# A hybrid decoder layer on one core: transposes and a sum of squares placed among the matmuls of the head's products

## Chip, core and metric

The kernel runs on one core of one Trainium2 chip. The metric is the device time of one execution in microseconds. It computes a whole layer in float32, in six stages one after another, each a block of its own with all engines joined at its end. The change touches stage 2 alone.

## What is computed

The part of the reference that stage 2 covers, for 1088 tokens (1024 of the prompt, 8 sequences of 8 sample tokens):

```python
b_gate, c_gate, h_conv, q, k, v, g, z, u_a, u_b = _split_cols(h @ w_in)
pre = c_gate * h_conv                      # causal convolution over 3 tokens
y_a = (b_gate * conv) @ w_out_conv
log_a = log_sigmoid(z @ w_gk + b_gk) / GATE_NORMALIZER
o, S = _gla_chunked(q * DK_HEAD ** -0.5, k, v, log_a, gla_state)   # chunks of 64
# in a chunk, with b = cumsum(log_a):
#   scores = causal((q e^b) (k e^-b)^T);  o = (q e^b) S + scores v
#   S_new  = e^(b_end) S + (k e^(b_end - b))^T v
o = _rmsnorm(o, gla_norm_w)                # over the 256 columns of a head
y_b = (o * silu(g)) @ w_out_gla
```

There are 4 heads, with 128 columns of q and k and 256 of v and g each. The routed experts of later stages fill the second half of the run and are the same in both kernels.

## The kernel before

**Layout.** All activations of stage 2 lie transposed: 128 features on the partitions, 1088 tokens along them. The normed input is kept as two fp32r parts, high and low (`hx`). A product of 128 output features (`split_product`, L477) is 72 matmuls: 8 slices of the contraction, times three terms (high by high, high by low, low by high), times three pieces of tokens (384, 384, 320). It accumulates in one of two PSUM tiles, `acc[0]` and `acc[1]`; product n uses `acc[n % 2]`.

**Loop over the heads** (L639 on TensorE, and one like it on each engine). A head has products 0 to 13. Product 0 is the gate's, a small one from z (L667 to L671). Products 1 to 12 take units 0 to 11 of the weights: q, k, the two halves of v, the two halves of g, and then twice the three of the convolution (C, h, B). Product 13 (L734 to L740) multiplies the squares of the head's output by a matrix of ones, which sums them over the features. So it isn't a product with weights. It is 6 matmuls of plain float32, which the trace shows as 12 records. Before a product, `claim` (L640) waits until its PSUM tile is free, and `unit` (L643) also until the weights are split.

**Weights.** SyncE loads a unit into `wr` (L616 to L619) once the last user of that buffer is split. ScalarE makes the high part (`weights`, L760) and VectorE the low part (L850). Each engine does this for unit n after product n. GpSimd fills rows of the buffer `y_d` with zeros (L595), once a head, after it has stored the gated output `og` of the head before (L602).

**Transposes.** The chunk recurrence needs the decayed k and the two halves of v with the tokens on the partitions. `turn` (L654) makes three groups of three transposes; each group goes to one bank, `side[0]` or `side[1]` in turn, and VectorE copies it out (`kend_groups` L882, `v_groups` L895). A group waits until the one two before it is copied. The decayed k is turned between products 4 and 5, the first half of v between 5 and 6, the second half between 6 and 7. VectorE runs, in program order: copies of k, split of unit 6, `out_gate(0)` (waits for product 5 and for ScalarE's sigmoid of it), copies of the first half of v, split of unit 7, `out_gate(1)`, copies of the second half, and `S` set to zero (L921).

**Recurrence.** The order of work of products 7 to 12 is written out by `head_order` (L457): 29 steps of the recurrence stand among their matmuls, one after each twelfth, from matmul 23 of product 7 on (matmuls are counted from 0). The first is a "score" step, which waits for the last copy and for `S` (L688, L689). The last four update the states of the sample sequences, in product 12. ScalarE copies the outputs into `oT` (L813); the last of these copies belongs to the step after matmul 23 of product 12.

**End of a head.** VectorE splits unit 13 and multiplies product 12 into `yc` (L982). ScalarE waits for this (L814), issues the store of `yc`, squares `oT` into `t1` and `t2` (L818), and takes the root of product 13 into `t1` (L821). VectorE inverts it (L986) and makes `og` (L988, L989). Then ScalarE may read the next head's product 0 (L766 to L768), and the chain of the gate begins: three functions on ScalarE, a scan on VectorE (L855, L857), the exponentials (L775 to L778), and q times its decay (L867), which frees the PSUM tile that product 3 needs.

Of the kernel before, what the change touches and what calls it, by code (L numbers as in the profile page):

```python
# [22 lines left out]
ALU = mybir.AluOpType  # L23
# [37 lines left out]
def tok(t):  # L61

    return (t * P, P) if t < NT else (TP, TS)
# [393 lines left out]
def head_order():  # L457

    steps = [(kind, t) for t in range(NT) for kind in ("score", "first", "second")]
    steps += [("score", NT), ("sample", 0), ("sample", 1), ("sample", 2), ("sample", 3)]  # L460
    events, n = [], 0
    for b in range(6):
        for m in range(NMM):
            events.append(("mm", b, m))
            if m % 12 == 11 and m > 12 and n < len(steps):
                events.append(("gla", n, steps[n]))
                n += 1
        events.append(("block", b, None))
    assert n == len(steps)
    return events, len(steps)  # L470


TERMS = ((0, 0), (0, 1), (1, 0))
NMM = KD * len(TERMS) * len(PIECES)

# [9 lines left out]
def stage2(g):  # L485
# [4 lines left out]
    PROD0 = 5  # L490
    NBL = 14
    hx = g.hx
    og, yc = g.hT[:, 0:2, :], g.hT[:, 2:4, :]
    with ExitStack() as st:
# [11 lines left out]
        t2 = sb("t2", [P, T + 18])  # L506
        oT = sb("oT", [P, 2, T])
        kendT = sb("kendT", [P, NT + 1, DK])
        km = sb("km", [TS, NB, DK])
# [35 lines left out]
        km_ready = sem("km_ready")  # L545
        osq_ready = sem("osq_ready")
        og_done = sem("og_done")
# [79 lines left out]
        def _(pe):  # L627
# [11 lines left out]
            with pe.Fori(0, HEADS) as h:  # L639
                def claim(n):  # L640
                    pe.wait_ge(free[n % 2], h * (NBL // 2) + (n // 2 + 1))

# [4 lines left out]

                def product(n):
                    unit(n)
                    for m in range(NMM):  # L650
                        mm = split_product(nc, g.acc[n % 2], ws[(n - 1) % 2], hx, m)
                    mm.then_inc(prod, 1)

                def turn(r, src, groups):  # L654

                    for q in range(groups):
                        if r + q < 2:
                            pe.wait_ge(o_copied, h * (NT + 1) + 1)
                            pe.wait_ge(gla_v, h * NSTEP + 1)
                        else:  # L660
                            pe.wait_ge(side_free, h * 9 + (r + q))
                        for t in range(3 * q, 3 * q + 3):
                            s, n = tok(t)
                            mm = nc.tensor.transpose(g.side[(r + q) % 2][0:n, (t % 3) * P:(t % 3 + 1) * P], src[:, s:s + n], g.ident[:])
                        mm.then_inc(side_done, 1)

# [5 lines left out]
                for n in range(1, 5):  # L672
                    product(n)
                pe.wait_ge(free[0], h * 7 + 3)
                turn(0, oT[:, 1, :], 3)
                product(5)
                pe.wait_ge(free[1], h * 7 + 3)
                turn(3, t1, 3)
                product(6)
                pe.wait_ge(free[0], h * 7 + 4)  # L680
                turn(6, t2, 3)

# [40 lines left out]
                for kind, x, y in events:  # L723
                    if kind == "gla":
                        gla_step(x, *y)
                    elif kind == "mm":
# [4 lines left out]
                        if y == NMM - 1:  # L731
                            mm.then_inc(prod, 1)

                claim(13)  # L734
                for e in range(2):
                    pe.wait_ge(osq_ready, h * 2 + e + 1)
                    for i, (s, n) in enumerate(PIECES):
                        mm = nc.tensor.matmul(g.acc[1][:, i, 0:n], g.ones[:], (t1, t2)[e][:, s:s + n],
                                              start=(e == 0), stop=(e == 1))
                mm.then_inc(prod, 1)  # L740

        @blk.scalar
        def _(act):
# [10 lines left out]
            with act.Fori(0, HEADS) as h:  # L754
                ch.loop(h, 2)

                def product(n):
                    act.wait_ge(prod, h * NBL + (PROD0 + n + 1))

# [5 lines left out]
                product(0)  # L765
                act.wait_ge(og_done, h + 1)  # L766
                for d, s in zip(flat2(t2[:, 0:T]), slot2(g.acc[0])):
                    x = nc.scalar.activation(d, s, ACT.Identity, bias=g.vec[:, bass.ds(h + V_BGK, 1)])  # L768
                x.then_inc(free[0], 1)
                act.wait_ge(free[0], h * (NBL // 2) + 2)  # L770
                ch.step(nc.scalar.activation(t1[:, 0:T], t2[:, 0:T], ACT.Abs))
# [27 lines left out]
                for kind, x, y in events:  # L799
                    if kind == "block":  # L800
                        n = 7 + x
                        product(n)
                        weights(n + 1)
                        if x % 3 == 0:
                            for d, s in zip(flat2(yc[:, x // 3, :]), slot2(g.acc[n % 2])):
                                i = nc.scalar.activation(d, s, ACT.Copy)
                            i.then_inc(free[n % 2], 1)
                    if kind == "gla" and (y[0] == "second" or y == ("sample", 0)):
                        t = y[1] if y[0] == "second" else NT
                        s, n = tok(t)  # L810
                        act.wait_ge(gla_mm, h * NSTEP + x + 1)
                        src = g.side[1][:, 0:2 * P].rearrange("p (e c) -> p e c", e=2)[:, :, 0:n]
                        nc.scalar.activation(oT[:, :, s:s + n], src, ACT.Copy).then_inc(o_copied, 1)  # L813
                act.wait_ge(free[0], h * 7 + 8)  # L814
                act.dma_start(g.yc_d[bass.ds(h * 2, 2)].rearrange("k p t -> p k t"), yc).then_inc(yc_out, 16)
                act.wait_ge(o_copied, h * (NT + 1) + (NT + 2))
                for e in range(2):
                    nc.scalar.activation((t1, t2)[e][:, 0:T], oT[:, e, :], ACT.Square).then_inc(osq_ready, 1)  # L818
                product(13)
                for d, s in zip(flat2(t1[:, 0:T]), slot2(g.acc[1])):  # L820
                    x = nc.scalar.activation(d, s, ACT.Sqrt, scale=1.0 / DV, bias=g.eps[:])  # L821
                x.then_inc(free[1], 1)
                assert ch.n == ch.per

        @blk.vector
        def _(dve):
# [17 lines left out]
            with dve.Fori(0, HEADS) as h:  # L844
# [30 lines left out]
                x.then_inc(kd_ready, 1)  # L875
                for d, s, e in zip(flat2(oT[:, 1, :]), slot2(g.acc[0]), flat2(oT[:, 0, :])):
                    x = V.tensor_tensor(d, s, e, ALU.mult)
# [3 lines left out]

                def kend_groups():  # L882
                    for r in range(3):
                        dve.wait_ge(side_done, h * 9 + r + 1)
                        src = g.side[r % 2][:].rearrange("p (u v) -> p u v", u=4)
                        m = 3 if r < 2 else 2
                        x = V.tensor_copy(kendT[:, 3 * r:3 * r + m, :], src[:, 0:m, :])
                        if r == 2:
                            x = V.tensor_copy(kendT[0:TS, NT, :], src[0:TS, 2, :])
                        x.then_inc(side_free, 1)  # L890
                    dve.wait_ge(side_free, h * 9 + 4)
                    V.tensor_tensor(km[:], kendT[0:TS, NT:NT + 1, :].to_broadcast([TS, NB, DK]),
                                    seqm[:].unsqueeze(2).to_broadcast([TS, NB, DK]), ALU.mult).then_inc(km_ready, 1)

                def v_groups(e):  # L895
                    for q in range(3):
                        r = 3 + 3 * e + q
                        dve.wait_ge(side_done, h * 9 + r + 1)
                        src = g.side[r % 2][:].rearrange("p (u v) -> p u v", u=4)
                        m = 3 if q < 2 else 2  # L900
                        x = V.tensor_copy(v[:, 3 * q:3 * q + m, e * P:(e + 1) * P], src[:, 0:m, :])
                        if q == 2:
                            x = V.tensor_copy(v[0:TS, NT, e * P:(e + 1) * P], src[0:TS, 2, :])
                        x.then_inc(side_free, 1)

# [79 lines left out]
                dve.wait_ge(free[1], h * 7 + 8)  # L985
                ch.step(V.reciprocal(t1[:, 0:T], t1[:, 0:T]))  # L986
                for e in range(2):
                    ch.step(V.tensor_tensor(oT[:, e, :], oT[:, e, :], t1[:, 0:T], ALU.mult))  # L988
                    x = V.scalar_tensor_tensor(out=og[:, e, :], in0=oT[:, e, :], scalar=g.vec[:, V_GNW + e:V_GNW + e + 1], in1=og[:, e, :],  # L989
                                               op0=ALU.mult, op1=ALU.mult)  # L990
# [1062 lines left out]
```

## Time and profile before

| | |
|---|---|
| runs of the kernel before | 3037.09 us median of 3 (3035.71 to 3043.03) |
| profiled execution | 3035.94 us, of which its span is 3034.3 us |
| granted TensorE clock, mean | 0.914 of full speed |
| busy share: TensorE, VectorE, ScalarE, GpSimd | 84%, 45%, 32%, 11% |
| stage 2, from the first gate product to the end of the last head | about 180 to 1076 us |

The profiled execution lies 1.15 us under the median. A group of three matmuls of 384, 384 and 320 columns is one line of the timeline (x3). The end of such a line is modelled and runs over into the next line, so lengths of stretches are taken from start to start. The granted clock is 1.00 at 2.4 GHz and 0.50 at 1.2 GHz.

### The profile page before, as it was taken

Reading aid. Unit: us, or ns where it says so; the run is one execution under the profiler, and the core shown is the slowest. Engines: PE = TensorE matmul, PEld = TensorE weight load, DVE = VectorE, ACT = ScalarE, POOL = GpSimd, SP = SyncE. Lnnn points to the kernel's source line nnn. Section 1 sums busy time; section 2 is a strip of 40 time slices with the busy share of each in tenths; the row PEclk is TensorE's granted clock in tenths of the full one; section 3 lists DMA queues with packets and bytes.
Section 4 is the critical chain, followed back from the end, with each engine's and each line's share of the span. In section 5 each row is a group of like instructions: output and inputs, shape, how many; then the busy total and the mean of one; then the engine's idle time right before and its main releaser. Section 6 shows DMA issues by size and latency. Waiting matters only on the chain. (4 is left out here: it accounts for less than half of the span.)

```text
span 3034.3 us, 41777 instructions
## 1 busy us (share of the span) xinstructions
PE 2539.3 (84%) x13068; PEld 2163.6 (71%) x13069; DVE 1370.9 (45%) x1724; ACT 974.0 (32%) x1088; POOL 322.2 (11%) x289
## 2 busy tenths in 40 slices
PE   7788998988998959999996926999999899999700
PEld 3268888878888759999995613778777778888500
DVE  1232332342232231131326613776778766557378
ACT  0231131031121122221204001665667666556300
POOL 0000000000000000000000170111111111111055
PEclk9989999999899879999997957999999999999855
DMA  8541151151151131231223005988999988879297
GB/s 268 184 155 48 29 183 43 28 186 47 38 188 28 45 109 43 44 99 47 64 64 116 4 14 176 333 313 274 342 344 368 336 313 311 289 237 328 92 336 273
DMA packets 333603, 511.25 MB, mean 168 GB/s; under 512 B 15357, under 2 KB 261479, under 8 KB 333529
## 3 DMA queue, kind: packets, MB, share of 16 engines
q1 hardware_dynamic: 281336, 324.38, 33.7%
q0 software_dynamic: 36992, 129.95, 11.6%
q10 hardware_dynamic: 15200, 55.84, 5.0%
q8 instruction: 56, 0.92, 0.1%
q14 instruction: 19, 0.15, 0.0%
HBM read 392.52 MB, written 117.62 MB: 168 GB/s over the span
## 5 line engine op out<-in xcount | busy, mean ns | idle before, releaser
L1869 DVE TENSOR_TENSOR wgul<-raw,wguh 128x1536 fp32r<-128x1536 f32 (+1 forms) x192 | 296.6, 1578 | 96.4 <-ACT wguh L1793 92.6
L1793 ACT ACTIVATE wguh<-raw 128x1536 fp32r<-128x1536 f32 (+1 forms) x192 | 244.1, 1335 | 98.0 <-issue 52.9
L1694 POOL DMA_INDIRECT xg<-h_d,idx x98 | 144.3, 1473 | 855.7 <-PE acc L1715 807.6
L1720 PE MATMUL side<-wguh,xe1l 128*128 x392 | 163.9, 418 | 14.1 <-issue 11.2
L1720 PE MATMUL side<-wguh,xe0l 128*128 x392 | 164.0, 418 | 5.2 <-DVE wgul L1869 5.2
L1876 DVE TENSOR_TENSOR wdl<-rawd,wdh 128x2048 fp32r<-128x2048 f32 x64 | 146.6, 2290 | 28.7 <-ACT wdh L1799 27.5
L1722 PE MATMUL side<-wguh,xe1h 128*128 x392 | 155.6, 397 | 0.0
L1721 PE MATMUL side<-wgul,xe1h 128*128 x392 | 155.2, 396 | 0.0
L1722 PE MATMUL side<-wguh,xe0h 128*128 x392 | 155.1, 396 | 0.0
L1721 PE MATMUL side<-wgul,xe0h 128*128 x392 | 154.9, 395 | 0.0
L481 PE MATMUL acc<-h_hi,wu0hi 128*128 128x384 f32 (+1 forms) x576 | 134.6, 343 | 3.1 <-DVE wu0lo L852 3.1
L481 PE MATMUL acc<-h_hi,wu1hi 128*128 128x384 f32 (+1 forms) x576 | 136.4, 346 | 0.0
L481 PE MATMUL acc<-h_hi,wu1lo 128*128 128x384 f32 (+1 forms) x576 | 135.3, 344 | 0.0
L481 PE MATMUL acc<-h_lo,wu1hi 128*128 128x384 f32 (+1 forms) x576 | 133.3, 341 | 0.0
L481 PE MATMUL acc<-h_hi,wu0lo 128*128 128x384 f32 (+1 forms) x576 | 132.8, 339 | 0.0
L481 PE MATMUL acc<-h_lo,wu0hi 128*128 128x384 f32 (+1 forms) x576 | 132.2, 338 | 0.0
L1715 PE MATMUL acc<-ident,xg 128*128 128x128 f32 x784 | 104.1, 276 | 23.1 <-issue 11.9
L1799 ACT ACTIVATE wdh<-rawd 128x2048 fp32r<-128x2048 f32 x64 | 122.3, 1912 | 0.5
L1087 PE MATMUL acc<-h_hi,ws0hi 128*128 128x384 f32 (+1 forms) x480 | 107.8, 333 | 17.1 <-DVE ws0lo L1164 17.1
L1820 ACT ACTIVATE ys<-acc 128x1024 f32<-128x1024 f32 x98 | 100.3, 1024 | 63.0 <-PE acc L1722 62.5
L1715 PEld LDWEIGHTS acc<-ident,xg 128*128 128x128 f32 x784 | 91.6, 142 | 40.4 <-issue 18.1
L813 ACT ACTIVATE oT<-side 128x256 f32<-128x256 f32 (+1 forms) x36 | 13.5, 375 | 319.0 <-PE side L704 276.5
(349 smaller groups left out, 5366.3 us busy)
## 6 DMA issues: line engine op xcount, KB each, us to landing
raw<-we_gate SPq DMA_DIRECT2D x64, 1024.0 KB
raw<-we_up SPq DMA_DIRECT2D x64, 1024.0 KB
rawd<-we_down SPq DMA_DIRECT2D x64, 1024.0 KB
y_d<-ys ACTq DMA_DIRECT2D x98, 512.0 KB, 4.4
wr<-w_in SPq DMA_DIRECT2D x66, 512.0 KB, 8.0
y_d<-zero POOLq DMA_DIRECT2D x4, 8192.0 KB, 28.4
slab<-w_ada SPq DMA_DIRECT2D x16, 1536.0 KB, 7.2
xT_d<-xT SPq DMA_DIRECT2D x1, 4352.0 KB, 17.6
```

Of the source, the lines that this page charges most:

```text
L481: return nc.tensor.matmul(out[:, r % len(PIECES), 0:n], w[wi][:, k, :], x[xi][:, k, s:s + n], start=(k == 0 and r < len(PIECES)), stop=(k ...
L1087: mm = nc.tensor.matmul(g.acc[p][:, i, 0:w], ws[p][wi][:, k, :], x[xi][:, k, c:c + w], start=(k == 0 and n == 0), stop=(k == KD - 1 and n ...
L1694: pool.indirect_dma_start(out=xg[u][:], out_offset=None, in_=g.h2_d, in_offset=bass.IndirectOffsetOnAxis(ap=g.idx[:, b:b + 1], axis=0)).th ...
L1715: mm = nc.tensor.transpose(out[:, k, :], xg[u][:, k * P:(k + 1) * P], g.ident[:])
L1720: M(out, x[1], w[0], start=first, stop=False)
L1721: M(out, x[0], w[1], start=False, stop=False)
L1722: return M(out, x[0], w[0], start=False, stop=last)
L1793: A(wgu[0][:, p, lo:hi, :], raw[p][:, lo:hi, :], ACT.Copy).then_inc(gu_hi, 1)
L1799: A(wd[0][:, p], rawd[p][:], ACT.Copy).then_inc(d_hi, 1)
L1820: A(ys[u][:].rearrange("p (a c) -> p a c", a=2), yps, ACT.Copy).then_inc(ys_ready[u], 1)
L1869: V.tensor_tensor(wgu[1][:, p, lo:hi, :], raw[p][:, lo:hi, :], wgu[0][:, p, lo:hi, :].bitcast(F32), ALU.subtract).then_inc(gu_lo, 1)
L1876: V.tensor_tensor(wd[1][:, p], rawd[p][:], wd[0][:, p].bitcast(F32), ALU.subtract).then_inc(d_lo, 1)
```

## The change

The nine groups of transposes are no longer in three places between the products. Groups 0 to 4 come after matmuls 8, 20, 32, 44 and 56 of product 5, groups 5 to 8 after matmuls 28, 40, 52 and 64 of product 6. VectorE copies groups 0 to 4 before it turns to `out_gate(0)`, groups 5 to 8 before `out_gate(1)`.

The squares get tiles of their own (`osq`, in `hT`, which is idle in stage 2), and the root too (`root`). ScalarE squares right after its last copy into `oT`. The 6 matmuls with ones come after matmul 65 of product 12. Their root is taken before ScalarE waits for product 12. ScalarE reads the next head's product 0 once the multiply of product 12 is done (`free[0]`), and no longer waits for `og`. A head has 13 products counted in `prod` in place of 14. No DMA and no arithmetic is added or removed. The core of the diff (semaphores' declarations and unchanged copies left out):

```diff
@@ head_order
             if m % 12 == 11 and m > 12 and n < len(steps):
                 events.append(("gla", n, steps[n]))
                 n += 1
+            if (b, m) == (5, 65):
+                events.append(("osq", None, None))
+TURNS = {5: (8, 20, 32, 44, 56), 6: (28, 40, 52, 64)}
@@ stage2
-    og, yc = g.hT[:, 0:2, :], g.hT[:, 2:4, :]
+    og, yc, osq, root = g.hT[:, 0:2, :], g.hT[:, 2:4, :], g.hT[:, 4:6, :], g.hT[:, 6, :]
+        kend = oT[:, 1, :]
@@ TensorE
-                def turn(r, src, groups):
-
-                    for q in range(groups):
-                        if r + q < 2:
...
+                def turn(r):
+
+                    src = (kend, t1, t2)[r // 3]
+                    if r == 0:
+                        pe.wait_ge(free[0], h * 7 + 3)
+                    elif r == 3:
+                        pe.wait_ge(free[1], h * 7 + 3)
+                    elif r == 6:
+                        pe.wait_ge(free[0], h * 7 + 4)
+                    if r < 2:
+                        pe.wait_ge(o_copied, h * (NT + 1) + 1)
+                        pe.wait_ge(gla_v, h * NSTEP + 1)
+                    else:
+                        pe.wait_ge(side_free, h * 9 + r)
+                    for t in range(3 * (r % 3), 3 * (r % 3) + 3):
+                        s, n = tok(t)
+                        mm = nc.tensor.transpose(g.side[r % 2][0:n, (t % 3) * P:(t % 3 + 1) * P], src[:, s:s + n], g.ident[:])
+                    mm.then_inc(side_done, 1)
+
+                def product(n, groups=()):
+
                     unit(n)
                     for m in range(NMM):
                         mm = split_product(nc, g.acc[n % 2], ws[(n - 1) % 2], hx, m)
-                    mm.then_inc(prod, 1)
+                        if m == NMM - 1:
+                            mm.then_inc(prod, 1)
+                        if groups and m in TURNS[n]:
+                            turn(groups[TURNS[n].index(m)])
...
-                turn(0, oT[:, 1, :], 3)
-                product(5)
-                turn(3, t1, 3)
-                product(6)
-                turn(6, t2, 3)
+                product(5, range(0, 5))
+                product(6, range(5, 9))
...
-                claim(13)
-                for e in range(2):
-                    pe.wait_ge(osq_ready, h * 2 + e + 1)
-                    for i, (s, n) in enumerate(PIECES):
-                        mm = nc.tensor.matmul(g.acc[1][:, i, 0:n], g.ones[:], (t1, t2)[e][:, s:s + n],
-                                              start=(e == 0), stop=(e == 1))
-                mm.then_inc(prod, 1)
+                    elif kind == "osq":
+                        claim(13)
+                        for e in range(2):
+                            pe.wait_ge(osq_ready, h * 2 + e + 1)
+                            for i, (s, n) in enumerate(PIECES):
+                                mm = nc.tensor.matmul(g.acc[1][:, i, 0:n], g.ones[:], osq[:, e, s:s + n],
+                                                      start=(e == 0), stop=(e == 1))
+                        mm.then_inc(osq_mm, 1)
@@ ScalarE
                 product(0)
-                act.wait_ge(og_done, h + 1)
+                act.wait_ge(free[0], h * 7 + 1)
...
+                        if t == NT:
+                            act.wait_ge(o_copied, h * (NT + 1) + (NT + 2))
+                            for e in range(2):
+                                nc.scalar.activation(osq[:, e, :], oT[:, e, :], ACT.Square).then_inc(osq_ready, 1)
+                    if kind == "osq":
+                        act.wait_ge(osq_mm, h + 1)
+                        act.wait_ge(og_done, h + 1)
+                        for d, s in zip(flat2(root), slot2(g.acc[1])):
+                            x = nc.scalar.activation(d, s, ACT.Sqrt, scale=1.0 / DV, bias=g.eps[:])
+                        x.then_inc(free[1], 1)
                 act.wait_ge(free[0], h * 7 + 8)
                 act.dma_start(g.yc_d[bass.ds(h * 2, 2)].rearrange("k p t -> p k t"), yc).then_inc(yc_out, 16)
-                act.wait_ge(o_copied, h * (NT + 1) + (NT + 2))
-                for e in range(2):
-                    nc.scalar.activation((t1, t2)[e][:, 0:T], oT[:, e, :], ACT.Square).then_inc(osq_ready, 1)
-                product(13)
-                for d, s in zip(flat2(t1[:, 0:T]), slot2(g.acc[1])):
-                    x = nc.scalar.activation(d, s, ACT.Sqrt, scale=1.0 / DV, bias=g.eps[:])
-                x.then_inc(free[1], 1)
@@ VectorE
-                kend_groups()
+                for r in range(3):
+                    turned(r)
+                dve.wait_ge(side_free, h * 9 + 4)
+                V.tensor_tensor(km[:], kendT[0:TS, NT:NT + 1, :].to_broadcast([TS, NB, DK]),
+                                seqm[:].unsqueeze(2).to_broadcast([TS, NB, DK]), ALU.mult).then_inc(km_ready, 1)
+                for r in range(3, 5):
+                    turned(r)
                 weights(6)
                 out_gate(0)
-                v_groups(0)
+                for r in range(5, 9):
+                    turned(r)
                 weights(7)
                 out_gate(1)
-                v_groups(1)
...
-                ch.step(V.reciprocal(t1[:, 0:T], t1[:, 0:T]))
+                ch.step(V.reciprocal(root, root))
```

## Rows read from the trace of the kernel before

**Rows 1.** The page: busy time of each engine.

```profile
PE 2539.3 (84%) x13068; PEld 2163.6 (71%) x13069; DVE 1370.9 (45%) x1724; ACT 974.0 (32%) x1088; POOL 322.2 (11%) x289
```

**Rows 2.** Waits of the PE array, 178 to 1110 us: total, times, longest.

```profile
PE side L664 <- DVE v L901: 33.4, 8, 4.9
PE acc L738 <- ACT t L818: 22.1, 4, 5.6
```

**Rows 3.** Timeline of the second head's transposes: start, us, engine, line.

```profile
453.68 0.82 PE L664 MATMUL side<-ident,oT 128*128 128x128 f32 x6
456.72 0.55 PE L664 MATMUL side<-ident,oT 128*128 128x128 f32 x3 [2.22 <-DVE kendT L887]
...
489.57 0.82 PE L664 MATMUL side<-ident,t 128*128 128x128 f32 x6
...
492.00 1.35 DVE L910 TENSOR_TENSOR hT<-acc,hT 128x768 f32<-128x768 f32 x2
...
494.43 1.25 PE L481 MATMUL acc<-h_hi,wu0hi 128*128 128x384 f32 x3
...
497.26 0.66 PE L481 MATMUL acc<-h_hi,wu0hi 128*128 128x384 f32 x3
```

**Rows 4.** Windows: length, busy time by engine, granted clock (PEclk), DMA share.

```profile
300.00:330.00 30.00, 29.19 (x174) 26.50 (x173) 10.38 (x19) 3.17 (x5) 0.00 (x0) 1.00 0.08 22
...
457.00:469.00 12.00, 12.00 (x75) 12.00 (x73) 1.96 (x4) 0.00 (x0) 0.00 (x0) 1.00 0.42 131
475.00:478.00 3.00, 3.00 (x12) 2.96 (x12) 0.81 (x3) 0.00 (x0) 0.00 (x0) 0.50 0.33 99
...
622.00:646.00 24.00, 24.00 (x144) 23.70 (x143) 16.26 (x11) 11.22 (x11) 2.39 (x2) 1.00 0.35 132
...
185.00:188.00 3.00, 3.00 (x15) 3.00 (x14) 0.00 (x0) 2.94 (x4) 0.00 (x0) 0.73 0.59 235
```

**Rows 5.** Timeline from the second head's last product into the third head.

```profile
606.14 0.66 PE L481 MATMUL acc<-h_hi,wu1lo 128*128 128x384 f32 x3
...
609.07 1.41 DVE L982 TENSOR_TENSOR hT<-acc,t 128x768 f32<-128x768 f32 x3
...
612.30 6.07 PE L738 MATMUL acc<-t,ones 128*128 128x384 f32 x12 [5.50 <-ACT t L818]
...
616.71 1.16 PEld L738 LDWEIGHTS acc<-t,ones 128*128 128x128 f32 x4 [0.28 <-issue]
618.41 1.32 ACT L821 ACTIVATE t<-acc,eps 128x768 f32<-128x768 f32 x2 [3.86 <-PE acc L738]
...
619.73 2.08 PE L670 MATMUL acc<-zT,wgk 16*128 16x384 f32 x6 [1.35 <-issue]
621.74 0.76 PE L481 MATMUL acc<-h_hi,wu0hi 128*128 128x384 f32 x3
...
630.67 1.35 DVE L989 SCALAR_TENSOR_TENSOR hT<-oT,vec,hT 128x1088 f32<-128x1088 f32 x1
...
648.67 0.62 PE L481 MATMUL acc<-h_hi,wu0hi 128*128 128x384 f32 x2 [2.67 <-DVE wu0lo L852]
```

**Rows 6.** Timeline of the end of the last head.

```profile
1049.72 0.66 PE L481 MATMUL acc<-h_hi,wu1lo 128*128 128x384 f32 x3
...
1063.41 6.95 DVE L986 RECIPROCAL t<-t 128x1088 f32<-128x1088 f32 x1 [9.35 <-ACT t L821]
...
1074.32 1.35 DVE L989 SCALAR_TENSOR_TENSOR hT<-oT,vec,hT 128x1088 f32<-128x1088 f32 x1
```

**Rows 7.** Timeline: the first head's gate product.

```profile
179.87 3.98 PE L670 MATMUL acc<-zT,wgk 16*128 16x384 f32 x6 [3.82 <-DVE zT L841]
```

**Rows 8.** Timeline: zero fill of y_d, and the weights loaded behind it.

```profile
638.21 1.67 POOL L595 DMA_DIRECT2D y_d<-zero  x1 [4.81 <-DMA og_d<-hT]
...
669.58 1.23 DVE L852 TENSOR_TENSOR wu0lo<-wr,wu0hi 128x1024 fp32r<-128x1024 f32 x1 [17.30 <-ACT wu0hi L763]
```

**Rows 9.** Timeline of weight loads after an update of the sample states.

```profile
384.62 0.47 PEld L481 LDWEIGHTS acc<-h_hi,wu1lo 128*128 128x128 f32 x3 [0.33 <-issue]
```

More of the change, by code:

```diff
@@ L490, in stage2 @@
     PROD0 = 5
-    NBL = 14
+    NBL = 13
     hx = g.hx
-    og, yc = g.hT[:, 0:2, :], g.hT[:, 2:4, :]
+    og, yc, osq, root = g.hT[:, 0:2, :], g.hT[:, 2:4, :], g.hT[:, 4:6, :], g.hT[:, 6, :]
     with ExitStack() as st:
@@ L545, in stage2 @@
         km_ready = sem("km_ready")
-        osq_ready = sem("osq_ready")
+        osq_ready, osq_mm = sem("osq_ready"), sem("osq_mm")
         og_done = sem("og_done")
@@ L640, in claim @@
                 def claim(n):
-                    pe.wait_ge(free[n % 2], h * (NBL // 2) + (n // 2 + 1))
+                    pe.wait_ge(free[n % 2], h * 7 + (n // 2 + 1))
                 def unit(n):
@@ L646, in unit @@
                     pe.wait_ge(w_lo[(n - 1) % 2], h * 6 + ((n - 1) // 2 + 2))
-                def product(n):
+                def turn(r):
[16 more added lines that the diff above has]
+                def product(n, groups=()):
                     unit(n)
@@ L651, in product @@
                         mm = split_product(nc, g.acc[n % 2], ws[(n - 1) % 2], hx, m)
-                    mm.then_inc(prod, 1)
-                def turn(r, src, groups):
-                    for q in range(groups):
-                        if r + q < 2:
[L658 to L665, printed above, removed]
+                        if m == NMM - 1:
+                            mm.then_inc(prod, 1)
+                        if groups and m in TURNS[n]:
+                            turn(groups[TURNS[n].index(m)])
                 claim(0)
@@ L673, in _ @@
                     product(n)
-                pe.wait_ge(free[0], h * 7 + 3)
-                turn(0, oT[:, 1, :], 3)
-                product(5)
-                pe.wait_ge(free[1], h * 7 + 3)
-                turn(3, t1, 3)
-                product(6)
-                pe.wait_ge(free[0], h * 7 + 4)
-                turn(6, t2, 3)
+                product(5, range(0, 5))
+                product(6, range(5, 9))
                 def gla_step(i, kind, t):
@@ L769, in _ @@
                 x.then_inc(free[0], 1)
-                act.wait_ge(free[0], h * (NBL // 2) + 2)
+                act.wait_ge(free[0], h * 7 + 2)
                 ch.step(nc.scalar.activation(t1[:, 0:T], t2[:, 0:T], ACT.Abs))
@@ L875, in _ @@
                 x.then_inc(kd_ready, 1)
-                for d, s, e in zip(flat2(oT[:, 1, :]), slot2(g.acc[0]), flat2(oT[:, 0, :])):
+                for d, s, e in zip(flat2(kend), slot2(g.acc[0]), flat2(oT[:, 0, :])):
                     x = V.tensor_tensor(d, s, e, ALU.mult)
@@ L880, in _, with turned @@
                 weights(5)
[L882 to L904, printed above, removed]
+                def turned(r):
+                    dve.wait_ge(side_done, h * 9 + r + 1)
+                    src = g.side[r % 2][:].rearrange("p (u v) -> p u v", u=4)
+                    q, e = r % 3, r // 3 - 1
+                    m = 3 if q < 2 else 2
+                    dst = kendT if r < 3 else v[:, :, e * P:(e + 1) * P]
+                    x = V.tensor_copy(dst[:, 3 * q:3 * q + m, :], src[:, 0:m, :])
+                    if q == 2:
+                        x = V.tensor_copy(dst[0:TS, NT, :], src[0:TS, 2, :])
+                    x.then_inc(side_free, 1)
                 def out_gate(e):
@@ L985, in _ @@
                 dve.wait_ge(free[1], h * 7 + 8)
-                ch.step(V.reciprocal(t1[:, 0:T], t1[:, 0:T]))
+                ch.step(V.reciprocal(root, root))
                 for e in range(2):
-                    ch.step(V.tensor_tensor(oT[:, e, :], oT[:, e, :], t1[:, 0:T], ALU.mult))
+                    ch.step(V.tensor_tensor(oT[:, e, :], oT[:, e, :], root, ALU.mult))
                     x = V.scalar_tensor_tensor(out=og[:, e, :], in0=oT[:, e, :], scalar=g.vec[:, V_GNW + e:V_GNW + e + 1], in1=og[:, e, :],
```

## The prediction

> **What bounds the kernel now.** I began with the page. TensorE is busy for 84% of the span, no other engine for half of it [rows 1]. The list of waits says where TensorE stood in stage 2. In 178 to 1110 us it waited 33.4 us, 8 times, at the transposes for VectorE's copies of v, and 22.1 us, 4 times, for ScalarE's squares [rows 2]. Both are waits of the kind "once or twice a head", at the two places that the change touches. The timeline shows what stands there, and the windows show what a wait costs beyond itself. After the stop at the first half of v the granted clock is 0.50 for the whole window 475 to 478, while TensorE has work all the time; in undisturbed products it is 1.00, and 144 matmuls take 24.0 us [rows 4]. So in stage 2 the time is a sum of products at a fixed rate, of stops, and of slow stretches behind the long stops. I price the change from start to start of matmuls, which holds all three.
>
> **The transposes.** From the first transpose of k to the first matmul of product 7 are 494.43 - 453.68 = 40.75 us [rows 3]. Two products of that are 24.0 [rows 4], so the three stops cost 16.75 us. Behind them three groups of three matmuls take 497.26 - 494.43 = 2.83 us in place of 1.5, 1.3 more [rows 3]. In all 18.1 us a head.
>
> In their new places the transposes still cost TensorE their own time. Six of them are 0.82 us, 0.137 each [rows 3], so 27 cost 3.7 us. What of the stops is left? I went through the waits in the new order, counting from the end of product 4. Before, VectorE split unit 5 first and then copied, and this let the third group start 3.0 us after the first (456.72 against 453.68 [rows 3]). In the new order the third group stands at matmul 32, over 5.5 us in, so it doesn't wait. Groups 3 and 4 come 2 us apart, and each needs one copy, of the group two before it. Group 7 needs the copy of group 5, and that stands behind `out_gate(0)`, which for the second half ends 3.8 us after its product [rows 3]; with ScalarE's table load ahead of the first sigmoid I allow 5 us. Group 7 comes after matmul 52 of product 6, at over 8.7 us, so this is covered too. Products 6 and 7 claim tiles that were read long before. What gets closer is the first score step. It needs `S` cleared, which VectorE does after `out_gate(1)`. Counted from the end of product 6, the gate multiply ends after 492.00 + 1.35 - 489.57 = 3.8 us [rows 3], and the clearing at about 4.1. TensorE arrives after 24 matmuls, at 4.0. I put 0.3 us for it. So a head pays 4.0 in place of 18.1. **Saved: 14.1 us a head, 56.4 us in four.** The other heads show the same three stops.
>
> **From one head to the next.** Product 12's next matmul would have started at 606.14 + 0.50 = 606.64, and product 3 starts at 648.67, with products 1 and 2 between [rows 5]. 648.67 - 606.64 - 24.0 = 18.0 us. In it stand the wait for the squares (5.50), the matmuls with ones (6.07, mostly at the slow clock), the small gate product (2.08), and 2.67 at the end, where product 3 waits for the chain behind `og` [rows 5].
>
> The new order, from the end of product 12:
> - The matmuls with ones now cost time inside product 12, at the full clock: 1.16 / 4 = 0.29 us a record [rows 5], 12 records, 3.5 us.
> - The gate product claims the tile of product 12, so it waits for the multiply of it, as the squares did. That one ended at 609.07 + 1.41, 3.8 us after the product [rows 5]. ScalarE's root (1.32 us [rows 5]) starts when the ones are done, 6 matmuls or 1.0 us before the product's end, and so delays the splitting of unit 13 by 0.3. The multiply ends at 4.1, and the gate product starts at 4.2. The 1.35 us of issue ahead of it [rows 5] falls into this wait.
> - A stop of 4.2 us brings the slow clock. The nearest row is the gate product of the first head: after 3.82 us of idle it takes 3.98 us rather than 2.08 [rows 7], and the window behind it is at 0.73 [rows 4], which is 1.4 us more for product 1. I take both: 3.9 + 1.4.
> - Product 3 no longer waits. `og` is done at 4.1 + 12.3 = 16.4, by the time from the reciprocal's start to the end of the last multiply [rows 6]. By the old order product 3 followed `og` by 648.67 - (630.67 + 1.35) = 16.65 us [rows 5], which would be 33.0, and products 1 and 2 end at 8.1 + 1.4 + 24.0 = 33.5. ScalarE's three functions now run beside the reciprocal, so it is earlier still.
>
> 3.5 + 4.2 + 3.9 + 1.4 = 13.0 in place of 18.0. **Saved: 5.0 us, at three boundaries 15.0 us.** The gain is small because the stop isn't removed: VectorE's multiply takes the place of the squares.
>
> **After the last head** stage 3 waits for `og`. Before: 1074.32 + 1.35 - (1049.72 + 0.50) = 25.45 us [rows 6]. After: 3.5 + 4.1 + 12.3 = 19.9. **Saved: 5.5 us.** What follows is a block of its own and moves as it is.
>
> **Queues.** No DMA is added. SyncE's loads hang on VectorE's splits, which keep their place after each product. ScalarE's store of `yc` still waits for the multiply. What moves is GpSimd's zero fill, since it follows `og`; it is a rival below. ScalarE's table loads are as many, and the squares stand under product 12, where ScalarE has nothing else.
>
> **Sum.** 56.4 + 15.0 + 5.5 = 76.9 us. The profiled execution was 3035.94, which gives 2959.0; the median lies 1.15 higher, so the forecast is 2960.
>
> **A rule that speaks against it.** First the rows. In 457 to 469, right after 9 transposes and a wait of 2.22 us, the clock is 1.00, and in 300 to 330, where float32 matmuls of the recurrence stand between the fp32r ones after every twelfth, it is 1.00 as well [rows 3, 4]. The sum goes by these. The Trainium skill, TensorE: Matmul & The Clock Gate, Part 4 (PE-mode transpose), says that transposes don't count as work for the clock as matmuls do. By the rule a stream cut by transposes could lose the full clock; by the rows a group of 0.4 us among 2 us of matmuls doesn't.
>
> **Bounds of what the trace doesn't show.** An interruption may cost more than its records. After an update of the sample states the weight load stands idle for 0.33 us [rows 9], while the array itself works on. At 0.33 for each of 36 groups that is 12 us more; at the other end three transposes after the wait took 457.02 - 456.72 = 0.30 us, which is from the x3 line to the next matmul, and the 27 would be 1 us cheaper a head, 4 in all. I take no extra cost, as the score steps show none. The gate product may find the full clock: 3 x (1.8 + 1.4) = 10 us less.
>
> **Rivals.**
> 1. Each group breaks the flow of the weight loads, 0.33 us: 2960 + 12 = 2972. For it: the gap in [rows 9]. Against: it is a gap of the loads, not of the array. 12%.
> 2. The boundaries keep the full clock: 2950. For it: the matmuls with ones keep TensorE at work until the end of product 12. Against: the stop is longer than the 3.82 of the first head [rows 7]. 7%.
> 3. The zero fill makes product 5 late. It fills the DMA queues, and the unit for product 5 was split only 669.58 + 1.23 - 638.21 = 32.6 us after it was issued [rows 8]. It is issued 6.2 us after `og` (638.21 against 632.02 [rows 5, 8]), so at 22.6 in the new count, and the split would end at 55.2. Product 5 wants to start at 33.5 + 24.0 = 57.5. The cover is 2.3 us. If the load lands 5 us later, 2.7 us are lost in three heads: 2968. 5%.
> 4. The other side: the transposes take the full clock from products 5 and 6. From matmul 9 of product 5 on these are 135 matmuls or 22.5 us, and they would take twice that, the transposes 3.7 more: 26.2 us a head, 105 in all, 2960 + 105 = 3065. It would be a loss once 73% of these stretches ran at the slow clock (76.9 of 105). For it stands the rule above, against it the two windows. 3%.
> 5. The change doesn't do what it says: the wait for VectorE goes from the gaps into the products, since a copy stands behind some gate multiply, and stalls come back at the groups and at the first score step. It would need 70 us of waits where I count 1. About 3030. 2%.
>
> The forecast itself has 71%.
>
> **The numbers.** About 0.3% (9 us) is what a measurement of this kernel can tell from no change. Rivals 1 to 3 lie within the range, which goes by the bounds: down 10 + 4 to 2946, up 12 and some of rival 3 to 2976. Faster 0.95, same 0.02, slower 0.03.
>
> **What the profile after must show.** Transposes in groups of three, 0.4 us each, with no idle time of TensorE before them. Products 5 and 6 with their groups some 27.7 us long, at clock 1.00. The list of waits without VectorE's copies of v; at the gate product 4 us, by VectorE's multiply. The matmuls with ones at 0.29 us. Product 3 without a wait. From head to head 19 us less. I am wrong if the clock in products 5 and 6 is below 1.00, if TensorE waits inside them, or if a later wait, at product 5 or at the first score step, has taken the time over.

## The result and the profile after

The changed kernel takes 2944.76 us (median of 8 runs, 2937.12 to 2950.54), the kernel before 3031.91 (8 runs, among them the three of the table). The ratio is 0.9708 (0.9691 to 0.9724): about 87 us less by the medians. I had forecast 2960 in a range from 2946 to 2976, a saving of 76.9 us. The direction and the mechanism held, the size didn't, and the time lies just below the range.

The page of the profiled execution after. TensorE's busy time is nearly that of [rows 1], in a shorter span:

```profile
span 2945.3 us, 41781 instructions
PE 2515.3 (85%) x13068; PEld 2146.0 (73%) x13069; DVE 1372.1 (47%) x1724; ACT 973.7 (33%) x1088; POOL 318.2 (11%) x289
```

The list of TensorE's waits, 178 to 1110 us:

```profile
PE acc L1080 <- PEq L497: 23.1, 1, 23.1
PE acc L1092 <- DVE ws0lo L1169: 14.0, 1, 14.0
PE acc L684 <- DVE hT L987: 12.1, 3, 4.0
PE side L710 <- DVE S L942: 3.2, 4, 0.8
```

Both waits of [rows 2] are gone. In their place stands one at the gate product (L684), 4.0 us at each of three boundaries, for VectorE's multiply of product 12. The first two lines are the start of stage 3, and the last is a wait inside the recurrence; the kernel before has all three, the last also with 0.8 us a head.

The timeline of TensorE in the second head, the counterpart of [rows 3]:

```profile
430.42 0.66 PE L484 MATMUL acc<-h_hi,wu0hi 128*128 128x384 f32 x3
...
431.92 0.49 PE L668 MATMUL side<-ident,oT 128*128 128x128 f32 x3
432.16 0.74 PE L484 MATMUL acc<-h_hi,wu0hi 128*128 128x384 f32 x3
...
455.84 0.49 PE L668 MATMUL side<-ident,t 128*128 128x128 f32 x3
...
457.31 0.66 PE L484 MATMUL acc<-h_hi,wu0hi 128*128 128x384 f32 x3
...
461.43 0.49 PE L699 MATMUL side<-qd,kd 128*128 128x128 f32 x2
```

Product 5 starts at 430.42, the first transposes (L668) stand after nine matmuls, the last at 455.84, and product 7 starts at 457.31. The two products and the nine groups take 26.9 us, and two products alone are 24.0, so a group costs 0.32 us. No group has idle time ahead of it. The first score step (L699) follows product 7's start by 4.1 us, the time of the 24 matmuls ahead of it, so it doesn't wait either. The window over the two products, counterpart of [rows 4], shows the clock at 1.00:

```profile
430.00:457.00 27.00, 27.00 (x174) 26.84 (x173) 10.12 (x17) 5.57 (x7) 0.00 (x0) 1.00 0.26 78
```

The timeline from the second head to the third, counterpart of [rows 5]:

```profile
568.93 3.82 PE L746 MATMUL acc<-hT,ones 128*128 128x384 f32 x12
...
572.79 1.32 ACT L830 ACTIVATE hT<-acc,eps 128x768 f32<-128x768 f32 x2 [14.93 <-PE acc L746]
573.09 0.65 PE L484 MATMUL acc<-h_hi,wu1lo 128*128 128x384 f32 x3
574.00 1.05 ACT L771 ACTIVATE wu1hi<-wr 128x1024 fp32r<-128x1024 f32 x1
575.09 1.22 DVE L863 TENSOR_TENSOR wu1lo<-wr,wu1hi 128x1024 fp32r<-128x1024 f32 x1 [6.29 <-ACT wu1hi L771]
576.23 1.41 DVE L987 TENSOR_TENSOR hT<-acc,t 128x768 f32<-128x768 f32 x3
...
577.77 3.99 PE L684 MATMUL acc<-zT,wgk 16*128 16x384 f32 x6 [4.04 <-DVE hT L987]
```

The matmuls with ones take 3.4 us inside product 12 (568.93 to 572.35, where the product's next matmul starts). Around the product's end (573.59) stands the chain that TensorE waits for: ScalarE's root, its split, VectorE's split, and only then the multiply. The gate product comes 4.2 us after the product and runs at the slow clock, as the windows show; product 1 (from 581.69) stays there until about 587:

```profile
577.00:582.00 5.00, 4.22 (x7) 2.14 (x8) 5.00 (x4) 0.02 (x1) 0.00 (x0) 0.50 0.57 178
582.00:586.00 4.00, 4.00 (x14) 4.00 (x14) 3.93 (x3) 3.94 (x5) 0.00 (x0) 0.50 0.48 192
588.00:610.00 22.00, 22.00 (x134) 22.00 (x134) 9.75 (x10) 7.70 (x8) 2.38 (x2) 1.00 0.58 220
```

**Where the time went, by stretches.** I cut stage 2 in every trace at the same starts of matmuls: A is the end of product 4 to the first score step, B from there to the end of product 12, C from a gate product to the end of product 4, D the end of product 12 to the next head's gate product, E the end of the last product 12 to stage 3. Sums over the heads, in us; the ones stand in D and E where they follow product 12, and in B (13.7) where they stand inside it.

| kernel | A | B | C | D | E | stage 2 | stage 3 to end |
|---|---|---|---|---|---|---|---|
| before | 184.1 | 433.7 | 211.9 | 40.7 | 32.4 | 902.8 | 1951.7 |
| before, again | 183.0 | 436.9 | 211.0 | 40.7 | 32.4 | 904.0 | 1942.7 |
| changed | 124.1 | 444.1 | 215.6 | 12.6 | 23.2 | 819.5 | 1949.1 |
| changed, again | 124.1 | 440.9 | 215.5 | 12.6 | 23.2 | 816.3 | 1941.0 |
| transposes only | 124.1 | 427.8 | 213.2 | 40.2 | 33.0 | 838.3 | 1948.1 |
| ones only | 184.0 | 442.3 | 216.0 | 12.6 | 23.2 | 878.1 | 1946.4 |

Stage 2 became 85.5 us shorter in the mean of the two pairs. From one head's gate product to the next it is 198.9 to 202.0 us in place of 219.3 to 222.5. A gave 59.4, B 6.5 once the ones are taken out of it, and C, D and E together 19.6 with the ones put back. Stage 3 to the end differs by 8 to 9 us between two executions of one kernel, so the 2.6 us between the first profiles of the two kernels there can't be told from that scatter.

### The profile page after: what moved, and what is told of

Read it like the earlier page. It is cut to its first block and busy times, and to the rows that moved or that the text cites. A ratio compares the mean times of both kernels' runs of the same rounds, so it can differ in the third digit from the quotient of the medians.

```text
span 2945.3 us, 41781 instructions
## 1 busy us (share of the span) xinstructions
PE 2515.3 (85%) x13068; PEld 2146.0 (73%) x13069; DVE 1372.1 (47%) x1724; ACT 973.7 (33%) x1088; POOL 318.2 (11%) x289
## 5 line engine op out<-in xcount | busy, mean ns | idle before, releaser
L1720 PE MATMUL acc<-ident,xg 128*128 128x128 f32 x784 | 104.2, 276 | 23.2 <-issue 11.8
L1810 ACT ACTIVATE xe0h<-acc 128x1024 fp32r<-128x1024 f32 x49 | 50.3, 1026 | 198.5 <-PE acc L1720 158.6
```

Source lines behind the costliest of these rows:

```text
L1720: mm = nc.tensor.transpose(out[:, k, :], xg[u][:, k * P:(k + 1) * P], g.ident[:])
```

## The experiments

Each kernel was timed in five rounds against the kernel before, and every ratio is to the kernel before. Where two changed kernels are compared, their stretches say more than their times, which come from different comparisons.

**The kernel before, again.** No edit.

> The kernel before, once more, against itself. Theory A (all of the gain lies in stage 2; the rest of the difference between the two profiles is the spread of single executions): ratio 1.000 within 0.001, and its profile differs from the first profile of before by some us outside stage 2 and in the stretch of each head from the first score step to the end of product 12, which was 106.9 us in two heads and 110.0 in the other two. Theory B (the change also shortens the later stages, by 2.6 us from the start of stage 3 on): this profile has the same 1952 us from the first matmul of stage 3 to the end, within 0.5.

Ratio 0.9999 (0.9990 to 1.0009). Stage 3 to the end took 1942.7 us in place of 1951.7, and B was 106.9 in one head and 110.0 in three, where the first profile had two of each. So theory A holds, and a single profile doesn't fix the times of B and of the later stages to better than some us.

**The changed kernel, again.** No edit.

> The changed kernel once more. Theory A (what the forecast missed is the spread of single executions, the clock's slow stretch in product 12 and the price of the transposes): ratio 0.971; the stretch from the first score step to the end of product 12 is 110.6 or 112.2 us in each head, the 31.0 us from product 4 to the first score step come back to the tenth, and stage 3 to the end lies anywhere in 1943 to 1952. Rival (the change shortens the later stages by some 4 us): stage 3 to the end stays near 1949 and the kernel before's stays higher than that in the mean.

2941.69 us, ratio 0.9688 (0.9675 to 0.9701). A is the same to the tenth. B was 109.1 in one head, lower than I had expected of any, and 110.6 in the others. Stage 3 to the end was 1941.0, 2 us below the bound that I had given, so it doesn't stay near 1949 as the rival asks. The kernel before had 1951.7 and 1942.7: a gain of 2 us in the later stages is neither shown nor ruled out.

**The two parts alone.** With the transposes alone, the old end of a head is back, the ones behind the last event of `head_order`:

```diff
-            if (b, m) == (5, 65):
-                events.append(("osq", None, None))
...
+    events.append(("osq", None, None))
...
-                act.wait_ge(free[0], h * 7 + 1)
+                act.wait_ge(og_done, h + 1)
```

(ScalarE squares and takes the root behind the store of `yc`.) With the ones alone:

```diff
-                product(5, range(0, 5))
-                product(6, range(5, 9))
+                for r in range(0, 3):
+                    turn(r)
+                product(5)
+                for r in range(3, 6):
+                    turn(r)
+                product(6)
+                for r in range(6, 9):
+                    turn(r)
```

(and VectorE's copies in their old order).

> Only the transposes are interleaved; squares, ones and root stand behind the last product of the head as before. Theory A: from the end of product 4 to the first score step 31.0 us in place of 46, so 15 us a head, 60 in all: ratio 0.980. Rival (the two parts need each other, because the clock's state or the chain at the head's start carries over from one to the other): the two parts alone don't add up to the 87 us of both; then this one is 0.983 or less of a gain.

> Only the squares, the ones and the root are moved, and the wait for og is dropped; the transposes stand between the products as before. Theory A: 15 us at the three boundaries and 5 to 8 at the end of the last head, 20 to 23 us: ratio 0.993. The forecast's own terms give 20.5. Rival (as in the run with the transposes alone): over 27 us, ratio under 0.991, what is missing to 87 from the 60 of the transposes.

The transposes alone: 2966.87 us, 0.9769 (0.9753 to 0.9786). The ones alone: 3006.11 us, 0.9908 (0.9893 to 0.9923). Both gave more than I had put down: the second is worth some 28 us by its ratio, over the 27 that I had written for the rival. The two gains sum to a ratio of 0.9677, and the whole change reached 0.9708 and 0.9688. The table says where the surplus lies. With the transposes alone A gave exactly the 15 us a head, but B came out at 427.8, some 7.5 us under the kernel before, though its code is the same. With the ones alone C, D and E gave 19 us, near the 20.5 of the forecast, and B without the ones was again 7 us lower. In the whole change A, D and E are the same as in the parts, and B gave 6.5 once and not twice. So the parts don't need each other, and what is left over is B.

**The wait for `og` put back.**

```diff
-                act.wait_ge(free[0], h * 7 + 1)
+                act.wait_ge(og_done, h + 1)
```

> The changed kernel, but ScalarE again waits for og before it reads the head's gate product. By the forecast's step product 3 then follows og by 16.65 us, at 16.2 + 16.65 = 32.9 us after product 12, and products 1 and 2 end at 34.8 (measured in the changed kernel): no wait, the same time within 2 us. Rival (the dropped wait is part of the gain): product 3 waits and the run is 3 x 3 us or more slower.

2944.01 us, 0.9715 (0.9696 to 0.9735). As expected, this part of the change is worth nothing by itself: the chain to product 3 has room either way.

**VectorE's old order of copies.** Only where groups 3 and 4 are copied:

```diff
-                for r in range(3, 5):
-                    turned(r)
                 weights(6)
                 out_gate(0)
-                for r in range(5, 9):
+                for r in range(3, 9):
                     turned(r)
```

> The changed kernel, but VectorE copies groups 3 and 4 behind the first gate multiply, as the kernel before did, so only the order on VectorE is undone. Theory A: the copies then start about 5.1 us after product 5; group 5 (at 4.8 us in product 6) waits for the copy of group 3, group 6 for that of group 4, together 1 us or less a head, no change that can be told: within 2 us of the changed kernel. Rival (VectorE's order is what makes the interleaving pay): 3 us a head and the clock falls, 12 us or more.

2954.03 us, 0.9742 (0.9729 to 0.9755), some 9 us slower than the changed kernel, and 10 us slower than the kernel with the wait for `og` kept, which was timed in the same comparison. Its list of waits has a line that the changed kernel's lacks:

```profile
PE side L668 <- DVE v L900: 2.8, 4, 0.7
```

A grew by 0.92 us a head, 3.7 in all: the wait was as large as expected. The rest of the 9 us isn't in A. In the profile B was 113.8 in the first head and C a microsecond more. I had said "within 2 us", and this was a miss. So VectorE's new order is worth the 3.7 us of A; whether the rest is its effect too, or the scatter of B and C, isn't shown.

**The wait filled.** 24 matmuls with unused results ahead of the gate product:

```diff
+                pe.wait_ge(o_copied, h * (NT + 1) + 1)
+                for m in range(24):
+                    nc.tensor.matmul(g.side[1][:, 0:384], ws[0][0][:, m % KD, :], hx[0][:, m % KD, 0:384], start=True, stop=True)
                 claim(0)
```

> The changed kernel with 24 matmuls of 384 columns (4.0 us, results unused) put into TensorE's wait of 4.2 us at a head's start, so that the wait is full and nothing else changes. This measures the clock's part of a boundary. Theory A (the slow clock comes from the wait): the gate product takes 2.1 us in place of 3.9 and product 1 loses nothing, so 4.4 us a boundary, 13 in all, ratio 0.967. Rival (in the run with the multiply first the clock fell after a wait of 1.6 us and the gate product of 2.1, so the gate product with its 16 rows brings the clock down by itself): product 1 stays slow for 2 to 3 us, and only 1.8 x 3 = 5 us come back, ratio 0.969 to 0.970.

2935.53 us, 0.9676 (0.9662 to 0.9689), the time that theory A gave. The timeline of TensorE at the second boundary:

```profile
575.22 4.33 PE L683 MATMUL side<-h_hi,wu0hi 128*128 128x384 f32 x24
579.48 2.09 PE L687 MATMUL acc<-zT,wgk 16*128 16x384 f32 x6
581.50 0.76 PE L484 MATMUL acc<-h_hi,wu0hi 128*128 128x384 f32 x3
582.10 0.67 PE L484 MATMUL acc<-h_lo,wu0hi 128*128 128x384 f32 x3
```

With the wait full, the gate product takes 2.1 us and product 1 is fast from its first matmul. C is 50.1 us in every head, which is four products and the gate product and nothing else; in the first profile of the changed kernel it was 53.3 to 54.6. So the slow clock of a boundary comes from the wait, and costs 3.2 to 4.5 us, against 3.2 in my sum (1.8 + 1.4). C fell by 15 us, 12 of them at the three boundaries and 3 in the first head, where the same wait is filled too. B rose by 4.7 against the first profile of the changed kernel, up to 113.7 in the last head, so a part of what the boundary gave went back in B.

**The multiply first.**

```diff
-                    weights(n + 1)
+                    if x < 5:
+                        weights(n + 1)
...
                         i.then_inc(free[slot], 1)
+                        if x == 5:
+                            weights(n + 1)
```

> The changed kernel, and VectorE multiplies product 12 before it splits unit 13, not behind it. The theory of the boundary is that the stop of 4.2 us stands for ScalarE's root and split (1.5 us) and VectorE's split (1.2) ahead of the multiply, and that the stop costs as much again in clock (gate product 3.9 us in place of 2.1, product 1 2.7 us longer). By it the stop falls to 1.6 us, the clock stays at 1.00, and a boundary loses 2.5 + 1.8 + 2.7 = 7 us, three of them 21, the end of the last head 2.5 more: 23 us under the changed kernel, ratio 0.963 to before. Rival 1: the clock falls all the same, since the gate product uses 16 rows; then 10 us, ratio 0.967. Rival 2: the wait goes to product 2 or 3, which needs unit 13 or q; then nothing.

2930.19 us, 0.9665 (0.9644 to 0.9686). The wait fell to 1.6 us as expected, but the clock fell too:

```profile
570.11 2.90 PE L684 MATMUL acc<-zT,wgk 16*128 16x384 f32 x6 [1.59 <-DVE hT L988]
...
572.94 1.27 PE L484 MATMUL acc<-h_hi,wu0hi 128*128 128x384 f32 x3
574.01 1.11 PE L484 MATMUL acc<-h_lo,wu0hi 128*128 128x384 f32 x3
```

The gate product begins fast and ends slow, and product 1's groups of three take 0.91 us in place of 0.50. This is rival 1 of the expectation: stage 2 took 803.5 us, 14 under the mean of the changed kernel's two profiles, where the theory had 23 and the rival 10. A wait of 2.2 us among transposes left the clock alone [rows 3, 4], one of 1.6 us with the gate product of 16 rows behind it did not; filled, the same gate product did no harm. So neither the wait alone nor the gate product alone does it in these rows, but the two together do.

**The gate product inside product 1**, with the multiply first as well:

```diff
-                claim(0)
-                pe.wait_ge(wgk_in, h * 16 + 16)
...
+                unit(1)
+                for m in range(NMM):
+                    mm = split_product(nc, g.acc[1], ws[0], hx, m)
+                    if m == NMM - 1:
+                        mm.then_inc(prod, 1)
+                    if m == 17:
+                        claim(0)
+                        pe.wait_ge(wgk_in, h * 16 + 16)
...
```

> The multiply first, as in the run of that name, and the gate product of the next head stands after matmul 17 of product 1 instead of ahead of it, so TensorE has product 1 to do while VectorE multiplies product 12. Theory: no stop and no slow clock at the boundary; against the changed kernel the 4.2 us of wait, 1.8 of the gate product and 2.6 of product 1 go, 8.6 us at three boundaries, and 1.3 at the end of the last head: 27 us, ratio 0.962. Rival: the gate's chain starts 1 to 2 us later and product 3 waits for it with a stop that brings the slow clock back; then 15 us or less.

2914.71 us, 0.9614 (0.9601 to 0.9627). TensorE idles 0.50 us at a boundary, for ScalarE's root, and the window over it has the full clock:

```profile
562.00:576.00 14.00, 13.50 (x75) 12.14 (x74) 13.70 (x9) 9.20 (x11) 0.00 (x0) 1.00 0.45 144
```

C, D and E together fell from 251.4 us to 221.9, so the theory's 27 us are there. B rose to 447.2, and stage 2 as a whole is 25 us shorter than in the mean of the changed kernel's two profiles.

**The block of small matmuls.** To see what moves B, I spread the first sample step of product 12. It has 16 matmuls of 8 columns, 32 records in the trace. The product's matmuls 24 to 47 now stand among them, and the three other sample steps move behind these (that part of the edit isn't printed):

```diff
...
                                 for b in range(NB):
+                                    if b % 2 == 0:
+                                        for y in range(24 + 12 * e + 3 * (b // 2), 27 + 12 * e + 3 * (b // 2)):
+                                            split_product(nc, g.acc[0], ws[1], hx, y)
...
```

> The changed kernel, and in product 12 the 32 matmuls of 8 columns of the first sample step no longer stand in one block: three matmuls of the product follow each fourth of them (the three other sample steps move to matmuls 52, 58 and 64). It tests what makes the stretch of product 12 differ by 3 us between heads. Theory (the clock falls behind the block of small matmuls, and where in it decides between 3 and 6 us of loss): the clock is 1.00 through product 12, and the stretch is 107.6 us in all four heads in place of 110.6 and 112.2: 12 to 14 us, ratio 0.966 to 0.967. Rival (the clock isn't the cause; the difference is in waits for VectorE): no change or slower, since the sample steps now stand closer to one another.

(Where the expectation says 32 matmuls, it counts records.) Windows of the changed kernel in and behind the step, which starts at 547.89, in product 12 of the second head:

```profile
548.00:553.00 5.00, 5.00 (x38) 4.76 (x39) 3.19 (x3) 0.00 (x0) 0.00 (x0) 0.98 0.37 88
553.00:557.00 4.00, 4.00 (x13) 3.30 (x12) 0.87 (x2) 2.81 (x4) 0.00 (x0) 0.50 0.08 17
557.00:561.00 4.00, 4.00 (x11) 2.78 (x10) 0.88 (x2) 0.86 (x1) 0.00 (x0) 0.50 0.00 0
```

and of the kernel with the step spread, the same place:

```profile
549.00:560.00 11.00, 11.00 (x72) 10.12 (x72) 3.95 (x5) 1.59 (x3) 0.00 (x0) 1.00 0.19 46
```

TensorE is busy in both, and what differs is the clock: spread, the 32 records cost 3.5 us in eight pieces of 0.44, and in the block, which begins at the full clock, 3.8. The slow stretch stands in the kernel before too. It fills a window of 6 us in the second head, and one of 13 us in the third, where B is 3 us longer:

```profile
590.00:596.00 6.00, 6.00 (x21) 5.14 (x21) 0.87 (x2) 0.28 (x1) 0.00 (x0) 0.50 0.21 48
808.00:821.00 13.00, 13.00 (x41) 10.92 (x41) 2.13 (x5) 0.28 (x1) 0.00 (x0) 0.50 0.03 6
```

From the first score step to the ones the changed kernel takes 106.0 us in three heads and 107.5 in one (in its second profile one head has 104.4); with the step spread it is 102.8 in all four, 14 us less over the four. So B's scatter is the clock in and behind the block of small matmuls. The time was 2939.03 us, 0.9665 (0.9649 to 0.9682), beside 0.9688 of the changed kernel in the same comparison: 3 us by the medians, with overlapping intervals, where the stretches say 11 to 14. The profiled execution of this kernel had 1951.1 us from stage 3 on and the changed one 1941.0. I can't say whether the later stages take something back or only scatter.

**Both together.** The last two edits in one kernel.

> The gate product inside product 1, the multiply first, and the sample step spread: the two gains should add, 30 us from the first and 12 to 14 from the second, if the clock stays at 1.00 through the whole of stage 2: ratio 0.957. Rival: they overlap, since both give back the same slow stretches at a head's end: ratio 0.961.

2909.66 us, 0.9582 (0.9568 to 0.9596): the fastest version, 32 us under the changed kernel in the same comparison. The interval holds the theory's 0.957 and not the rival's 0.961. From one head's gate product to the next it is 189.4 us three times, where the changed kernel's are 198.9 to 202.0, and the stretch from the first score step to the ones 102.8 in every head. The window over the four heads has the full clock:

```profile
185.00:937.00 752.00, 745.70 (x4396) 695.17 (x4394) 272.46 (x411) 157.22 (x198) 13.09 (x14) 1.00 0.30 91
```

## Why the prediction was right in kind and wrong in size

- **What bounds stage 2**: right. TensorE's work, its stops, and the slow clock behind them; the filled wait shows the last part directly.
- **Transposes**, 14.1 us a head: mis-sized by 0.8. A shows 14.9 in the mean, 59.4 in all against 56.4. A group costs 0.32 us where I took 0.41, the row of six transposes with its modelled end, and not the 0.30 that I kept as the lower end; and the first score step doesn't wait, where I had put 0.3. The waits that I walked through came out as none. Group 5, which the prediction doesn't name, leans on VectorE's new order: with the old one it waits 0.7 us.
- **Boundaries and the last head**, 15.0 + 5.5: right in sum, 19.6 in C, D and E, of which the last head gave 5.8. The wait of 4.2 us came as worked out, by the chain named. Product 1's share of the slow clock was 1.4 to 2.7 us, not 1.4. That product 3 has room without the dropped wait was right.
- **The stretch from the first score step to the end of product 12**: this is the step that failed. I moved the ones into it and let it stand otherwise, so its change was put at nothing. It holds a cost of 3 to 6 us a head that I didn't see, the slow clock in and behind the small matmuls, and this cost came out 6.5 us lower in all in the mean of the changed kernel's two profiles. It isn't the mechanism of the change: it was 7.5 us lower with the transposes alone, where the code of this stretch is the same, and as high as before with the wait filled. What decides how long the clock stays low there is open.
- **The anchor**: I set the sum on a median of three runs, 3037.09. Over all comparisons the kernel before had medians of 3031.1 to 3036.4. With the 3031.91 that stands beside the result, the same sum gives 2955.0, which is 10.2 over the measured time: 8.6 of these in stage 2 (3.0 + 6.5 - 0.9: the transposes, the stretch to product 12, and the boundaries), and 1.6 that the table doesn't place.
- **The range** took its lower end from two costs alone, the transposes and the boundary's clock. It left out the scatter of the base, which three runs between 3035.7 and 3043.0 showed, and that of product 12, which a comparison of the four heads in the one profile could have shown (106.9 and 110.0).
- **Rivals**: the extra price of a cut (1) didn't appear, nor the late product 5 (3), the loss of the clock among transposes (4) or new waits of 70 us (5). The boundaries didn't keep the full clock (2): the window after the wait is at 0.50. Of the rule from the Trainium skill, TensorE: Matmul & The Clock Gate, Part 4, that transposes don't count as work for the clock, no effect is seen at three transposes in 2.3 us: the window of products 5 and 6 is at 1.00. The clock did hold among them, and it fell at the small matmuls, which I hadn't asked about.

## What to carry to other kernels

Price a stop of TensorE from start to start of matmuls across it, since the slow clock behind it can cost as much as the stop; put transposes and small reductions between the matmuls of a product, and order the copying engine so that each copy is made before the group two further on. When a wait remains, give TensorE the next product and put the small one inside it, rather than only shortening the wait. Compare the same stretch in all repetitions of a loop before trusting a sum: what differs there is a cost that the sum lacks, and belongs in the range.

## What the hardware showed that I had not expected

- With TensorE busy throughout, the granted clock fell to 0.50 in and behind a step of 8-column matmuls (553 to 561 us above) and cost 1.6 to 4.7 us a head in the changed kernel's two profiles (104.4 to 107.5 us against 102.8); spread among 384-column matmuls, the same step left the clock at 1.00.
- After a wait of 1.6 us followed by six records with 16 rows the full clock was lost at all three boundaries, and after 2.2 us of wait among transposes it was not.
- Stage 3 to the end varied from 1941.0 to 1951.7 us between the profiled executions, with its code the same in all of them.
